# Building the diagonals of a group one group later, in a decoder layer with a PEER feed-forward

**Profile.** One profiled execution on the slowest core, in us unless ns is written; L12 is line 12 of the kernel. 1 busy time (PEld: TensorE's weight loads), 2 busy tenths in 40 slices (PEclk: granted clock), 3 DMA queues, 4 the chain that ended last, 5 costly groups with the idle time before them and its releaser, 6 DMA issues.

```text
span 799.9 us, 7608 instructions
## 1 busy us (share of the span) xinstructions
PE 676.8 (85%) x2208; PEld 368.0 (46%) x2208; DVE 524.6 (66%) x1395; ACT 240.0 (30%) x599; POOL 498.1 (62%) x533
## 2 busy tenths in 40 slices
PE   7998997999997988789888988888766677777776
PEld 5877675554443444345444554533322223323332
DVE  5665269949757666767676765666667676665454
ACT  6667545333232313113131313221212121202110
POOL 5011027677777777777777776777777767777750
PEclk9999998899999999999999999898899999999999
DMA  8954449999999999999999999999999999999994
GB/s 322 335 165 156 160 127 387 379 409 404 405 407 408 410 410 408 409 409 409 408 410 408 409 409 410 410 409 410 409 410 408 409 409 410 410 408 410 410 410 192
DMA packets 90087, 297.88 MB, mean 372 GB/s; under 512 B 8761, under 2 KB 14018, under 8 KB 90050
## 3 DMA queue, kind: packets, MB, share of 16 engines
q0 software_dynamic: 73728, 268.47, 84.5%
q1 hardware_dynamic: 16306, 28.97, 10.5%
q10 hardware_dynamic: 16, 0.00, 0.0%
HBM read 296.36 MB, written 1.05 MB: 372 GB/s over the span
## 4 chain that ended last, share of the span: by engine, by line
DMA 50%; PE 23%; POOL 11%; DVE 7%; issue 6%; ACT 3%; SPq 1%; POOLq 0%; DVEq 0%; ACTq 0%
DMA v_row<-in_peer_v_dram,expert 26%; DMA u_row<-in_peer_u_dram,expert 22%; PE bank L1571 11%; POOL v_row L543 6%; POOL u_row L529 5%; PE bank L1303 3%; PE bank L1489 3%; DVE u_row L1192 2%; PE xg L1436 2%; PE bank L1436 2%; DMA w_raw<-in_w_in_dram 1%; ACT w_hi L603 1%; PE bank L1324 1%; DVE soft L947 1%; DVE w_lo L904 0%
## 5 line engine op out<-in xcount | busy, mean ns | idle before, releaser
L1571 PE MATMUL bank<-v_row,diag 128*128 128x512 f32 x1002 | 477.4, 624 | 103.7 <-DMA v_row<-in_peer_v_dram,expert 102.7
L1192 DVE CUSTOM_DVE_ANT_0 u_row<-u_row,xg 128x1024 f32<-128x1024 f32 x254 | 307.9, 1220 | 183.8 <-DMA u_row<-in_peer_u_dram,expert 176.2
L1571 PEld LDWEIGHTS bank<-v_row,diag 128*128 128x128 f32 x1002 | 191.5, 199 | 345.1 <-issue 300.1
L529 POOL DMA_INDIRECT u_row<-in_peer_u_dram,expert x254 | 238.0, 937 | 96.1 <-issue 50.0
L543 POOL DMA_INDIRECT v_row<-in_peer_v_dram,expert x256 | 243.2, 950 | 81.5 <-issue 68.0
L816 ACT ACTIVATE h_gelu<-h_dot 128x4 f32<-128x4 f32 x64 | 13.1, 205 | 370.5 <-DVE h_dot L1192 370.5
L823 ACT ACTIVATE diag<-ident,act_w 128x128 f32<-128x128 f32 x251 | 85.0, 389 | 11.3 <-DVE act_w L1205 10.0
L430 POOL TENSOR_TENSOR normed<-qk_raw,t_qk_rs 128x512 f32<-128x512 f32 x4 | 4.1, 1048 | 56.0 <-DVE t_qk_rs L1028 56.0
L1303 PE MATMUL bank<-w_hi,xn_hi 128*128 128x512 f32 x80 | 32.8, 410 | 2.4 <-ACT qk_raw L638 2.4
L1303 PE MATMUL bank<-w_hi,xn_lo 128*128 128x512 f32 x80 | 31.9, 399 | 0.0
L1303 PE MATMUL bank<-w_lo,xn_hi 128*128 128x512 f32 x80 | 31.9, 399 | 0.0
(11 more groups left out here) (198 smaller groups left out, 591.1 us busy)
## 6 DMA issues: line engine op xcount, KB each, us to landing
w_raw<-in_w_in_dram SPq DMA_DIRECT2D x11, 1024.0 KB, 9.1
w_raw<-in_w_out_dram SPq DMA_DIRECT2D x4, 1024.0 KB, 5.2
v_row<-in_peer_v_dram,expert POOLq DMA_INDIRECT x256, 21.6
u_row<-in_peer_u_dram,expert POOLq DMA_INDIRECT x254, 21.5
wq<-in_peer_w_query_dram SPq DMA_DIRECT2D x3, 1024.0 KB, 10.8
wq_rest<-in_peer_w_query_dram SPq DMA_DIRECT2D x1, 3072.0 KB, 22.0
x_sb<-in_x_dram SPq DMA_DIRECT2D x2, 512.0 KB, 4.8
w_raw<-in_w_in_dram SPq DMA_DIRECT2D x2, 512.0 KB, 5.7
```

Source lines behind the costliest of these rows:

```text
L529: pool.indirect_dma_start(u_row(n)[:, :], None, peer_u[0], bass.IndirectOffsetOnAxis(ap=expert[:, u, s:s + 1], axis=0))\
L1192: dve.tensor_tensor_reduce(out=row[:, :], in0=row[:, :], in1=xg_row, scale=1.0, scalar=0.0, op0=ALU.mult, op1=ALU.add, accum_out=h_dot[:, ...
L1571: ins = mm(ps[y_bank(h, c)][:, :], diag[:, m % DIAG_RING, :], v_row(n)[:, c * COLS:(c + 1) * COLS], start=False, stop=True, skip_group_che ...
```

**Old kernel.**

- median of 3 runs: 801.66 us (799.99 to 802.54)
- profiled execution: 801.67 us, span 799.9 us, mean granted clock 0.952
- busy share of the span: PE 85%, DVE 66%, POOL 62%, ACT 30%
- chain that ended last: DMA 50%, PE 23%, POOL 11%, DVE 7%, issue 6%, ACT 3%
- 120-140 us: 388 GB/s, PE busy 14.14 of 20
- 140-150 us: 395 GB/s, PE busy 8.97 of 10
- 150-160 us: 360 GB/s, PE busy 10.00 of 10
- 160-180 us: 412 and 408 GB/s, PE busy 8.82 and 10.00 of 10
- 180-220 us: 403 and 405 GB/s, PE busy 20.00 of 20 twice
- 220-500 us: 408 to 409 GB/s, PE busy 32.56 to 35.97 of 40
- 700-780 us: 409 GB/s, PE busy 61.24 of 80

**Computes.**

```python
def chunk(xc):
    q = (xc @ w_query).reshape(PEER_CHUNK, PEER_HEADS, 2, PEER_D_HALF)
    sc = jnp.einsum('chpd,hpnd->chpn', q, sub_keys).astype(jnp.float32)
    s1, i1 = lax.top_k(sc[:, :, 0], PEER_TOPK)
    s2, i2 = lax.top_k(sc[:, :, 1], PEER_TOPK)
    ...
    best, pos = lax.top_k(cand, PEER_TOPK)
    experts = jnp.take_along_axis(cand_idx, pos, axis=-1)
    g = jax.nn.softmax(best, axis=-1)
    u_sel = u[experts]
    v_sel = v[experts]
    h = jax.nn.gelu(jnp.einsum('cd,chkd->chk', xc, u_sel), approximate=False)
    act = (h.astype(jnp.float32) * g).astype(v_sel.dtype)
    return jnp.einsum('chk,chkd->cd', act, v_sel)
```

**Modification.** ScalarE's loop runs over g as before, and takes the gelu of group g first. The diagonals built after it are now those of group g - 2 (`AHEAD = 2`) and no longer those of g - 1; the wait for their weights moves with them. The exponential of a unit's gate, every fourth group, is moved from behind the diagonals to ahead of them. The copies of queries and scores (all but those of the first two, which stay two rows behind) stand two rows behind TensorE's place in the row order and no longer six (`EVAC_LAG`).

```diff
--- before.py
+++ after.py
@@ -60,8 +60,9 @@
 WQ_ALONE = 4
 DIAG_RING = 8
 GROUP = 4
+AHEAD = 2
 LAG = 8
-EVAC_LAG = 6
+EVAC_LAG = 2
 QUERY_AT = [(8, 10), (8, 10), (8, 10), (10, 12), (8, 10)]
 ADDED_ROWS = (246, 248, 250, 252, 254)
 UNITS = HALVES * PEER_HEADS
@@ -830,14 +831,16 @@
             probs_evac(7)
             probs_evac(8)
             d_deviation(1)
-            for g in range(GROUPS + 1):
+            for g in range(GROUPS + AHEAD):
                 if g < GROUPS:
                     gelu(g)
                 if g == 11:
                     x2_deviation(1)
-                if g:
-                    act.wait_ge(act_ready, g)
-                    for n in range((g - 1) * GROUP, g * GROUP):
+                if g % UNIT_GROUPS == 2 and 1 <= (g + 2) // UNIT_GROUPS < UNITS:
+                    gate_exp((g + 2) // UNIT_GROUPS)
+                if g >= AHEAD:
+                    act.wait_ge(act_ready, g - AHEAD + 1)
+                    for n in range((g - AHEAD) * GROUP, (g - AHEAD + 1) * GROUP):
                         if n not in ADDED_ROWS:
                             diagonal(n)
                         if n == 9:
@@ -880,8 +883,6 @@
                             for c in range(2):
                                 act.activation(y_rows[0][:, c * COLS:(c + 1) * COLS], ps[y_bank(0, c)][:, :], ACT.Copy)\
                                    .then_inc(y_ready[0], 1)
-                if g % UNIT_GROUPS == 2 and 1 <= (g + 2) // UNIT_GROUPS < UNITS:
-                    gate_exp((g + 2) // UNIT_GROUPS)
 
         @block.vector
         def _(dve):
```

**Effect.** Slower: a run takes 0.95% more time than it did.

| | before | after |
|---|---|---|
| median | 801.89 us (799.99 to 802.54, 8 runs) | 809.2 us (808.03 to 810.71, 8 runs) |
| ratio | | 1.0095, 95% interval 1.0082 to 1.0107: slower by 7.3 us |
| span of the profiled execution | 799.9 us | 807.0 us |
| 120-240 us | 398 GB/s, PE busy 111.41 of 120 us | 369 GB/s, PE busy 100.61 of 120 us |
| 240-780 us | 409 GB/s | 409 GB/s |

The forecast was 804.8 us with a range of 801.2 to 808.5; the direction was right, but a slowdown of 3.2 us was forecast and 7.3 us were measured. All the missing transfer work lies before 240 us: 29 GB/s less over 120 us is 8.5 us of transfers at 409 GB/s.

A forecast was written before the change was run, and what follows sets the result against it. From about 165 us the kernel was taken as bound by its gathers. Of 5 to 6 us of early delay, some 3 us become idle transfers: 801.66 + 3.2 = 804.8 us, range 801.2 to 808.5.

The forecast's parts named there:

- In the late stage that is nearly free: Late groups: diagonals would be built just as v rows land, some 0.5 us late, 2 us behind an exponential; TensorE idles 3.13 us.
- The tail stays bound by landings: End of the run: v rows landing still set the finish, as before; no separate size given.
- The evacuations keep their place in time: Copies of queries and scores: two rows behind instead of six cancels the later group; no shift expected.
- starts near 153.8, 6 us late: Start, TensorE's first diagonal product: waits for group 2's gelu at 151.72, then table load and exponential, 1.5 us; previously 147.61.
- So the sixth key scores come 5 to 6 us later: Early TensorE work: busy without notable gap until 216, so the late start passes to these scores; VectorE already waits 10.9 us.
- and moves to about 192 or 193: GpSimd's gather at 186.98, which waited for unit 2's expert list, is issued at about 192 or 193 us.
- The queue holds only 2 to 3 us of work: Early transfer queue: landings take 8.4 us against 5.2 to 7; some 3 us of delay become idle transfers, never recovered.
- The rival: Transfer queue deeper than landing times suggest absorbs late gathers as TensorE catches up: 801.8 us; chance of within 0.3%: 0.33.

**Why the prediction was right on the side and short on the size.**

**The main cause.** The change makes TensorE's first diagonal product wait for one more group of dots and for an exponential with its table load. It starts at 153.15 us and not at 147.61, runs its first five rows at a low clock, and reaches what stands behind them 8.2 us late: the key scores, from which VectorE finds the expert numbers of unit 2 (the third set of sixteen rows), and with them GpSimd's next gathers. In this early part of the run the transfer queue has almost no reserve, so the late gathers leave it dry: 170, 325 and 351 GB/s in the three 10 us windows from 180 us on, where it was 410, 397 and 403. The kernel went from 801.89 to 809.2 us. With the changed order only from group 12 on it took 801.79 us (ratio 1.0002); with the changed order only up to there 810.02 us (ratio 1.0115). So the loss arises at the start and nowhere else.

**"In the late stage that is nearly free": right.** The argument was that the diagonals were one group old when their v rows landed, and would now be built just as the rows land. From group 12 on TensorE waited 84.1 us for diagonals, and 3.9 us for v rows, where it had waited some 94 us for v rows before; the time did not change. A group's first product came 0.55 us after the start of the gelu (591.73 and 592.28 us), where it had been 0.13 us (584.66 and 584.79); four rows then took 7 to 9 us of a period of some 10, and the transfers stayed at 409 GB/s.

**"The tail stays bound by landings": right.** Ahead of each of its last four rows TensorE waited 0.56 us for the v row to land, where it was 0.56 to 0.58 us before.

**"The evacuations keep their place in time": right in the trace.** The one wait of TensorE for a copy of scores between 165 and 186 us was 1.18 us in both kernels. No run changed this part alone.

**TensorE's first diagonal product "starts near 153.8, 6 us late": right.** It was 153.15 us. The exponential's share of this, estimated at 1.5 us, was 1.5 us: with the exponential back behind the diagonals the first product came 28.6 us after VectorE's first dot, and 30.1 with it ahead. That kernel took 806.62 us, some 2.5 us less than the whole change.

**"So the sixth key scores come 5 to 6 us later": the first term that failed, by its size.** They came at 181.42 us and not 173.18, 8.2 us later: 5.5 us of late start and 2.7 us in which the five rows ran longer. The missing term is the clock. TensorE idled 10.4 us, the granted clock fell from 1.00 to 0.50, the lower of its two levels (1.2 of 2.4 GHz), and stood there until about 158 us; the five rows took 11.56 us, 2.7 us more than before. With products added in that idle time the clock stayed at 1.00 and the rows took 8.85 us. That kernel took 807.35 us, with an interval too wide to say that this term reaches the end in full. Nor is 2.7 us its size in every execution: in the four traces that start late and leave TensorE idle the rows took 10.28 to 11.56 us, and in three with the old order at the start 8.85, 8.85 and 10.76. The Trainium skill, "TensorE: Matmul & The Clock Gate", Part 1, has it that the throttled clock is the default and that activity releases it; the trace agrees (0.50 from 146 us without a product, 1.00 again from 160 us, while products ran).

**GpSimd's first gather of unit 2 waits for the expert list "and moves to about 192 or 193": the right path, with the wrong delay on it.** The list came 13.4 us after the scores in both kernels, so the gather moved by what the scores did, from 186.98 to 195.24 us, 8.3 us. The prediction did not foresee a second effect of the same late scores. VectorE stood 19.8 us (10.9 before) ahead of them, with the dots of group 5 queued behind that wait; so the u buffers were not freed and GpSimd stood 6.59 us from 179 to 185.7 us, before it needed any new expert number. What that wait cost by itself is open, since the list would have held the gather until 195 us in any case. With the part of the routing that needs these scores moved behind the dots, both waits vanished and the list followed the scores in 8.2 us; the kernel took 805.49 us. The same move in the kernel before changed nothing (801.38 against 801.13 us).

**"The queue holds only 2 to 3 us of work", so that only some 3 us of the delay are lost: the second term that failed.** The number was read from landings of 8.4 us before. In the changed kernel the median was 6.4 us, inside the 5.2 to 7 us seen where bandwidth was below its full rate: v buffers that TensorE freed late had held GpSimd 1.26 us at 165 and 1.00 us at 175 us, before the long wait came. Of a delay of 8.3 us, 7.3 reached the time, so the queue took up about 1 us. A trace with the old order and a low clock at the first five rows says the same: there TensorE was 2.0 us late and 1.5 us of transfers were missing. With the sizes measured the sum reads: 5.5 us of late start and 2.7 us of clock, less 1 us of reserve, so about 7; the prediction had 5 to 6 us, no clock, and 2 to 3 us of reserve.

**The rival, a queue deep enough to absorb it (801.8 us),** was true of the later part of the run only: with the changed order from group 12 on the time did not move.

ScalarE's table load, which makes the exponential dear, takes 1.28 us here, and the exponential starts 0.01 us after it. The Trainium skill, "ScalarE: Activation LUTs", section "What ACT_TABLE_LOAD costs", adds a drain of about 1.38 us for each change of set; the trace has no room for it, neither between the gelu (ends at 151.28 us) and the load (starts at 151.30) nor behind the load (ends at 152.58).

**What to carry to other kernels.**

Moving one engine's work a group later is judged at the start of the pipeline, not in its steady state: the same shift that was free where a gather took some 20 us to land cost 7.3 us where it took 5 to 11. When a result comes late, look at the engine that waits for it and ask what stands behind that wait in its program order: moving that part of its program behind the next dots won back some 3 us. And when TensorE's idle time grows from one microsecond to ten, allow for a slower clock in the work behind it, here 1.4 to 2.7 us. Had the first groups kept their old order, the new one would have cost nothing, and gained nothing.

**What the runs showed of the hardware that was not expected.**

After 10.4 us without a product TensorE ran at the low clock until about 158 us, some 5 us into its next work; five rows cost 2.7 us more. In the run with the exponential put back 8.9 us of idle time cost 1.5 us (10.35 against 8.85 us), so the cost of such a gap is not the same from run to run. Nor does it take such a gap: in the kernel before TensorE idled 1.62 us ahead of 138.19 us, the granted clock was 0.50 from 140 us to nearly 146 while it worked, and 16 matmul records of 128x64 and 4 of 128x512 took 3.51 and 3.22 us, which took 1.96 and 1.94 us in the kernel after.

A gather of 512 KB landed 5.4 to 7.0 us after its issue where the queue was nearly empty (v rows issued from 160 to 200 us, after). Where the queue was fuller it took, in the kernel before, 17.8 us (median, issued from 200 to 240 us) and 22.3 us (issued from 400 to 440 us). The transfers ran at 403 to 412 GB/s in all three but for the dry spells: the landing time told how much was queued better than the bandwidth did.
